# Gates of the last block read from their stage, key searches beside the query projection, two more projections in three rounded products

### Which function is being tuned?

```python
def layer(h, i):
    zin = rms_norm(h, norm1_g[i]) @ w_in[i]                       # 1024 -> 2816
    y = concat([rglru_mixer(zin[:1024]), rwkv7_mixer(zin[1024:])])  # 512 + 512
    h = h + y @ w_out[i]                                          # output projection
    h = h + peer_ffn(rms_norm(h, norm2_g[i]))
    return h + (p[i] @ ple_w[i]) * sigmoid(rms_norm(h, norm3_g[i]) @ ple_gate[i])   # last projection

def peer_ffn(x):
    q = (x @ wq).reshape(tokens, 8, 2, 128)                       # query projection
    s = einsum('thsc,hskc->thsk', q, keys)                        # 16 score rows of 128 keys per token
    top_s, top_i = top_k(s, 16)                                   # key search
    best, c = top_k(top_s[:, :, 0, :, None] + top_s[:, :, 1, None, :], 16)
    e = top_i[:, :, 0][c // 16] * 128 + top_i[:, :, 1][c % 16]    # 128 experts per token
    gate = softmax(best)
    hid = einsum('td,tkd->tk', x, u[e])
    return einsum('tk,tkd->td', gate * gelu(hid), v[e])
```

### What does the change do?

Three things change.

The gates of block 2 are no longer written to HBM. `gate_d` is 256 columns wide (`ST`), `weigh` multiplies 256 columns from the loaded gates and 128 columns straight from `stage`. The buffers of the v stage that lay over `stage` move elsewhere.

The key search (parts 0 to 4) of the gathered group and of dense block 0 goes beside the query projection: after each pair of query tiles PE makes their scores (`early_scores`), and DVE searches them (`early`, `later`) between two evictions. The keys are loaded a second time for that (`k2`). In the u stage the routing steps stand in a table `STEPS`, cut finer (`chosen` in halves), with 12 routing pairs for blocks 1 and 2 and the hot pairs at 13, 33 and 53 rather than 18, 36 and 54. The turn of the decode inputs (`turn_d`) moves into the u stage, after slice 3. The first dotted row comes with pair 5 rather than 6.

The output projection and the `h` part of the last projection are made of three rounded products, as the query projection was. ACT makes the rounded weights and inputs, POOL the low weights, POOL and DVE the low inputs. In the last projection the square sums stand after the first tile.

```diff
+ST = DT - BLK
-HEAD_PAIRS, ROUTE_PAIRS, HOT_PAIRS = 8, 10, 8
+ROUTE_PAIRS, HOT_PAIRS = 12, 8
+HOT_AT = [13, 33, 53]
+ROWS_FROM = 5
+STEPS = {
+    1: (["1:5"], ["1:6"]), 2: (["1:7"], ["1:8"]), 3: (["1:c0a"], ["1:c0b"]), 4: (["1:c1a"], ["1:c1b", "1:9"]),
...
     # SP
-                sp_.wait_ge(gmat_out, (L + 1) * NB * GB)
-                for q in range(8):
-                    sp_.dma_start(gate_d[:, 16 * q:16 * q + 16, (NB - 1) * BLK:DT], stage[:, 16 * q:16 * q + 16, :]).then_inc(gate_saved[q // 2], 16)
...
-                    sp_.wait_ge(gate_saved[n // 32], (L + 1) * 32 * NB)
+                    sp_.wait_ge(gate_saved[n // 32], (L + 1) * 32 * (NB - 1))
     # POOL
+                pool.wait_ge(yh_ready, L * YS + 1)
+                tt(yl[0], ymix[:, 0:NT, :], yh[:, 0:NT, :].bitcast(F32), ALU.subtract).then_inc(yl_ready, 1)
+                for n in range(2):
+                    low_weight(L, OUT_0, n, n, ul, uh)
...
+                low_weights(L, PLE_0, PLE_T, wl1, wh1)
     # PE, output projection
-                tile(0, 0, ymix, range(NT), 0, False, closes=False)
+                for n in range(2):
...
+                    for k in range(NT):
+                        one_pass(2 * n, uh[n], k, yh[:, k, :], k == 0, False)
...
+                for n in range(2):
+                    for k in range(NT, KD):
+                        pe.wait_ge(yh_ready, L * YS + k - NT + 2)
+                        for lhs in (uh, ul):
+                            one_pass(2 * n, lhs[n], k, yh[:, k, :], False, False)
...
     # PE, query projection
-                    split_tile(L, 1, IN_T, n, uh, ul, qh, ql)
+                    split_tile(L, 1, Q_0, n, uh, ul, qh, ql)
                     if n == 0:
                         square_sum(1, 3 * L + 1, KD - 1, 4)
-                    elif n == 8:
+                    elif n % 2 == 0:
+                        early_scores(n // 2 - 1)
+                    if n == 8:
                         turn_x()
     # PE, last projection
-                    tile(j, j, pT, [KD, KD + 1], 4 + 2 * j, False)
-                    if n == 0:
+                    for k in range(2):
+                        last = one_pass(4 + 2 * j, wslot[:, j, :, :], KD + k, pT[:, k, :], k == 0, k == 1)
+                    last.then_inc(side_done, 1)
+                    if n == 1:
                         for k in range(KD):
                             square_sum(2, 3 * L + 2, k, 2)
-                        pe.wait_ge(hg_ready, (L + 1) * KD)
-                    elif n == 1:
                         pe.wait_ge(rms_ready, L * 3 + 3)
-                    tile(j, j, xn, range(KD), 2 * j, True)
+                    pe.wait_ge(high_ready, L * TILES + PLE_0 + n + 1)
+                    for w, (lhs, x_, ready) in enumerate(((wh1, g_high, yh_ready), (wh1, g_low, yl_ready), (wl1, g_high, None))):
...
     # ACT
+                av(yh[:, 0:NT, :], ymix[:, 0:NT, :], ACT.Copy).then_inc(yh_ready, 1)
+                for n in range(2):
+                    high_weight(L, OUT_0, n, uh)
                 av(sp[:, 12:13], epst[:, 0:1], ACT.Sqrt)
...
                 for k in range(KD):
+                    av(gh[:, k, :], h[:, k, :], ACT.Copy, scale=small_of("n3", k)).then_inc(yh_ready, 1)
                     square(2, k)
     # DVE
+                def early(j):
+                    dve.wait_ge(es_done, L * PH + j + 1)
...
                 for n in range(2, Q_T):
                     query(n)
+                    (later if n % 2 else early)(n // 2 - 1)
...
-                    tt(wf[n % 2], gf[n % NV], gs[n % NV], ALU.mult).then_inc(w_ready, 1)
+                    tt(wf[n % 2][:, 0:ST], gf[n % NV][:, 0:ST], gs[n % NV], ALU.mult)
+                    tt(wf[n % 2][:, ST:DT], gf[n % NV][:, ST:DT], stage[:, n, :], ALU.mult).then_inc(w_ready, 1)
...
                 for k in range(KD):
-                    ts(xn[:, k, :], h[:, k, :], small_of("n3", k), None, ALU.mult).then_inc(hg_ready, 1)
+                    dve.wait_ge(yh_ready, L * YS + NT + k + 2)
+                    stt(gl[k // NT][:, k % NT, :], h[:, k, :], small_of("n3", k), gh[:, k, :].bitcast(F32), ALU.mult, ALU.subtract).then_inc(yl_ready, 1)
```

More of the change, by code:

```diff
@@ L586, in _ @@
                         load_v(n + 2)
-                    if n == NV and L + 1 < DEPTH:
-                        back = slice(CN["eye"], CN["eye"] + D)
-                        sp_.dma_start(cn[:, back], const[:, back]).then_inc(const_in, 16)
                 def ple_tile(n):
@@ L636, in _ @@
                 pool.dma_start(wkv_out[L, 1], sts).then_inc(stored, 16)
+                for n in range(2, OUT_T):
+                    low_weight(L, OUT_0, n, n % 2, ul, uh)
                 for n in range(Q_T):
@@ L693, in split_tile, with one_pass, y_low, g_high @@
                 last.then_inc(tile_done, 1)
+            def one_pass(bank, lhs, k, rhs, first, last):
+                for a in range(2):
+                    done = mm(ps[:, bank + a, 0:HALF], lhs[:, k, :], rhs[:, a * HALF:(a + 1) * HALF], start=first, stop=last)
+                return done
+            def y_low(k):
+                return yl[k // NT][:, k % NT, :]
+            def g_high(k):
+                return gh[:, k, :]
+            def g_low(k):
+                return gl[k // NT][:, k % NT, :]
             def wide(bank, lhs, rhs):
@@ new lines, in _ @@
+                for n in range(2):
[3 more added lines that the diff above has]
+                            one_pass(2 * n, lhs[n], k, yh[:, k, :], False, False)
+                for n in range(2):
+                    for k in range(NT, KD):
+                        pe.wait_ge(yl_ready, L * YS + k - NT + 2)
+                        last = one_pass(2 * n, uh[n], k, y_low(k), False, k == KD - 1)
+                    last.then_inc(tile_done, 1)
@@ L953, in turn_x, with early_scores @@
                     last.then_inc(xt_done, 1)
+                def early_scores(j):
+                    pe.wait_ge(q_free, L * Q_T + 2 * j + 2)
+                    if j == 0:
+                        pe.wait_ge(keys_in, L * 32 + 16)
+                    elif j >= 2:
+                        pe.wait_ge(es_read, L * PH + j - 1)
+                    for w in range(4):
+                        q, at = 2 * j + w // 2, (G0, 0)[w % 2]
+                        last = mm(ps[:, 4 + j % 2, w * P:(w + 1) * P], qT[:, q, at:at + BLK], k2[:, q, :], start=True, stop=True)
+                    last.then_inc(es_done, 1)
                 for n in range(Q_T):
@@ L1313, in _ @@
                 av(rk, ps[:, 6, 0:QT], ACT.Sqrt, bias=epst[:, 1:2], scale=1.0 / HD).then_inc(std_out, 1)
+                for k in range(NT, KD):
+                    act.wait_ge(y_ready, L * NT + k - NT + 1)
+                    av(yh[:, k, :], ymix[:, k, :], ACT.Copy).then_inc(yh_ready, 1)
                 for k in range(OUT_T):
+                    if k + 2 < OUT_T:
+                        high_weight(L, OUT_0, k + 2, uh)
                     act.wait_ge(out_free, L * OUT_T + k + 1)
@@ L1904, in route @@
                         dve.drain()
-                    elif part in (1, 2):
-                        for q in range((part - 1) * n // 2, part * n // 2):
-                            mi(ti[:, q, 0:8].bitcast(U32), tv[:, q, 0:8], src(q))
-                            last = mr(key(q), tv[:, q, 0:8], src(q), NEG)
-                        if part == 2 and order == 2:
-                            last.then_inc(scd_read, 1)
+                    elif part[0] == "1":
+                        for q in share(4):
+                            mi(ti_[:, q, 0:8].bitcast(U32), tv_[:, q, 0:8], src(q))
+                            mr(key(q), tv_[:, q, 0:8], src(q), NEG)
@@ L1969, in route @@
                         dve.drain()
-                        chosen(0)
+                    elif part[0] == "c":
+                        chosen(int(part[1]), "ab".index(part[2]))
                     else:
-                        chosen(1)
                         dve.wait_ge(gexp, L * 5 + order)
@@ new lines, in _ @@
+                    if pair == 0:
+                        early(PH - 1)
+                    for step in early_steps:
+                        route(step)
+                    if is_hot:
+                        hot(b, 4 * (i - ROUTE_PAIRS))
+                        hot(b, 4 * (i - ROUTE_PAIRS) + 1)
+                    for d in range(first, middle):
+                        weigh_row(d)
+                    low_u(2 * pair + 1)
+                    if pair == 0:
+                        later(PH - 1)
@@ L2051, in low_v @@
+                    for step in late_steps:
+                        route(step)
+                    if is_hot:
+                        hot(b, 4 * (i - ROUTE_PAIRS) + 2)
+                        hot(b, 4 * (i - ROUTE_PAIRS) + 3)
+                    for d in range(middle, end):
+                        weigh_row(d)
                 def low_v(n):
                     dve.wait_ge(vh_ready, L * NK + n + 1)
-                    if n == 2:
```

(1 more changed line is left out.)

345 lines of the change are left out of this document (193 added, 152 removed), and 3 rows, old and new, of the table STEPS.

### What did one profiled run look like?

One profiled execution on the slowest core, in us unless ns is written; L12 is line 12 of the kernel. 1 busy time (PEld: TensorE's weight loads), 2 busy tenths in 40 slices (PEclk: granted clock), 3 DMA queues, 4 the chain that ended last, 5 costly groups with the idle time before them and its releaser, 6 DMA issues.

```text
span 3923.4 us, 65352 instructions
## 1 busy us (share of the span) xinstructions
PE 3634.0 (93%) x24642; PEld 3264.6 (83%) x24642; DVE 2873.5 (73%) x6232; ACT 1665.5 (42%) x3091; POOL 924.4 (24%) x742
## 2 busy tenths in 40 slices
PE   8889998898989799999998999989989897999998
PEld 8868898898989688888897778989989896888887
DVE  5765328998889588888367643299988895888883
ACT  4332123393938433333233222234839393333331
POOL 3200040232323233333032001312323242333320
PEclk9997999999999899999998879999999998999999
DMA  3200135789897999999121002357898989999971
GB/s 121 60 2 2 57 108 188 255 279 338 272 333 266 330 390 381 381 376 363 61 81 49 2 5 65 115 200 265 285 329 281 323 286 352 385 380 378 379 289 63
DMA packets 544663, 890.19 MB, mean 227 GB/s; under 512 B 37824, under 2 KB 361952, under 8 KB 543584
## 3 DMA queue, kind: packets, MB, share of 16 engines
q1 hardware_dynamic: 344896, 461.76, 33.6%
q0 software_dynamic: 92416, 336.17, 24.3%
q10 hardware_dynamic: 107040, 88.10, 6.7%
HBM read 778.21 MB, written 107.67 MB: 226 GB/s over the span
## 4 chain that ended last, share of the span: by engine, by line
PE 69%; DVE 13%; DMA 6%; ACT 5%; issue 2%; SPq 2%; ACTq 1%; DVEq 1%; POOL 1%
PE ps L1054 27%; PE ps L691 10%; PE ps L675 7%; PE ps L978 6%; DMA expert_inputs<-m 5%; PE ps L981 3%; PE ps L1015 3%; DVE m L1996 2%; ACT m L1376 2%; PE ps L814 2%; DVE m L2007 2%; PE ps L698 1%; SPq L558 1%; PE ps L667 1%; PE ps L824 1%
## 5 line engine op out<-in xcount | busy, mean ns | idle before, releaser
L1054 PE MATMUL ps<-m,m 128*128 128x512 f32 x4608 | 1067.9, 394 | 52.6 <-DVE m L2067 26.6
L1054 PEld LDWEIGHTS ps<-m,m 128*128 128x128 f32 x4608 | 869.0, 189 | 251.2 <-issue 53.2
L978 PE MATMUL ps<-m,m 128*128 128x384 f32 x4096 | 833.2, 346 | 14.1 <-ACT m L1349 13.7
L978 PEld LDWEIGHTS ps<-m,m 128*128 128x128 f32 x4096 | 723.9, 192 | 20.6 <-ACT m L1349 20.0
L652 POOL DMA_INDIRECT m<-in_u,m x320 | 354.3, 1107 | 1056.4 <-DVE m L2007 876.9
L1445 ACT ACTIVATE m<-m 128x1024 fp32r<-128x1024 f32 x256 | 271.5, 1061 | 701.3 <-PE ps L1054 655.2
L652 POOL DMA_INDIRECT m<-in_v,m x320 | 359.9, 1125 | 783.1 <-DVE ps L2079 556.0
L981 PE MATMUL ps<-m,m 128*128 128x384 f32 x2048 | 454.6, 344 | 93.7 <-DVE m L1996 93.3
L691 PE MATMUL ps<-m,m 128*128 128x272 f32 x3648 | 465.6, 289 | 7.8 <-ACT m L1120 4.6
L691 PEld LDWEIGHTS ps<-m,m 128*128 128x128 f32 x3648 | 460.0, 188 | 11.4 <-issue 5.4
L981 PEld LDWEIGHTS ps<-m,m 128*128 128x128 f32 x2048 | 370.7, 193 | 106.8 <-DVE m L1996 106.7
(11 more groups left out here) (272 smaller groups left out, 3965.4 us busy)
## 6 DMA issues: line engine op xcount, KB each, us to landing
m<-in_ut SPq DMA_DIRECT2D x512, 256.0 KB, 5.3
m<-in_v SPq DMA_DIRECT2D x256, 512.0 KB, 6.3
expert_inputs<-m ACTq DMA_DIRECT2D x256, 192.0 KB, 4.3
m<-gate_matrix SPq DMA_DIRECT2D x256, 192.0 KB, 5.2
m<-expert_inputs SPq DMA_DIRECT2D x256, 192.0 KB, 7.1
gate_matrix<-m ACTq DMA_DIRECT2D x32, 1024.0 KB, 14.2
m<-in_w_in SPq DMA_DIRECT2D x44, 512.0 KB, 3.9
m<-in_wq SPq DMA_DIRECT2D x32, 512.0 KB, 3.8
```

The lines of the kernel that those rows point to most:

```text
L978: mm(ps[:, j, 0:DT], uh[j][:, k, :], x_[:, k, :], start=(k == 0 and x_ is xh), stop=False)
L1054: last = mm(ps[:, 2 * t + a, :], lhs[s][:, t * BLK:(t + 1) * BLK], rhs[s][:, a * 512:(a + 1) * 512], start=(n + w == 0), stop=(n == NK - 1 ...
```

### What were the times without the change?

| | us |
|---|---|
| median of 3 runs | 3923.88 (3923.38 to 3925.37) |
| the profiled execution | 3925.24 |
| its span | 3923.4 |
| PE busy | 3634.0 (93%) |
| DVE busy | 2873.5 (73%) |
| ACT busy | 1665.5 (42%) |
| POOL busy | 924.4 (24%) |

### What happened to the run time?

The edit saved 2.2% of the run time.

The changed kernel takes 3839.37 us (median of four runs, 3827.59 to 3842.05) against 3924.11 for the kernel before beside it: a ratio of 0.9776, 95% interval 0.9759 to 0.9792. That is faster, inside the range, and 35 us above the forecast of 3804. The profiled execution took 3837.35, its span is 3835.6.

What follows compares the result with a forecast made beforehand. PE bounds the projections and v stage, DVE the u stage's head, with a hole between u and v stages. Savings of 59.9 us per layer, 119.8 in all, from 3925.2 give 3805.4; median 1.4 lower: 3804, range 3760 to 3842 (own 3785 to 3828).

Steps and rivals of the forecast that it cites:

- the output projection: Three rounded products there save 7.4 us per layer, bounds 4 and 10.4; its first two tiles lose 0.5.
- the query projection: Key searches beside it lose 4 us per layer, bounds 1 and 8, without new waits on DVE.
- the gates: Block 2's gates taken from stage: the 26.56 us hole between u and v stages becomes 3.9; 24 saved per layer.
- the second multiplication of the v stage: Splitting weigh in two adds 0.14 us per slice, 18 per layer on DVE, hidden by PE.
- the 1.3: Part of the 2.8 us per layer lost to PE's lower clock behind the hole, taken as saved; not if 4 us suffices.
- the u stage, 30 forecast: Moved key searches and finer routing steps save 30 us per layer there, 23 and 7; bounds 15 and 40.
- the head: U stage up to the first hot pair: 120.4 us of DVE work, 130 with waits, DVE setting the pace; 23 saved.
- the prediction's own sign of being wrong: The forecast is wrong if the first hot pair comes later than 140 us after slice 0; about 130 was expected.
- The last two pairs: Last two routing pairs of blocks 1 and 2: chosen in halves saves 3.5 us per block, bounds 0 and 5.
- Two added pairs per block: Pairs moved from the head of the u stage into blocks 1 and 2, costing 8.30 us each.
- The second rival: Transfers, not DVE, hold the u stage's routing pairs with gate writes: 15 saved rather than 30, 3834 us; chance 0.1.
- the last projection: Rounded products save 2.5 us per layer; bounds 3 lost (lower clock while PE crawls) and 8 saved; reciprocal starts at 24.

Runs made afterwards that it cites:

- the run with even steps: The changed kernel with the routing steps of dense blocks 1 and 2 spread evenly over their twelve pairs: 3802.43 us.
- the thin writes: The changed kernel with the gate writes of blocks 0 and 1 cut to a sixteenth of their bytes (most gates wrong): 3784.00 us.
- both gone: Changed kernel with even steps, 16-pair head, square sums between the last projection's high products, half gate writes, those writes cut to an eighth: 3708.92 us.
- the head with 16 pairs: The changed kernel with 16 pairs rather than 13 before the first hot pair and none after the last: 3788.85 us.
- the fastest one: Changed kernel with even steps, 16-pair head, interleaved square sums, half gate writes, and dotted rows moved from routing pairs of blocks 1 and 2 to hot pairs: 3694.88 us.

### Why the prediction came out as it did

**Right:** the output projection (7.4; a tile takes 6.36 and its square sum, and the first two tiles lost 0.35 where 0.5 was taken); the query projection (2.7 lost, bounds 1 and 8, DVE busy 59.33 of 109.54 and no new wait on it); the gates. The hole is 3.92, as summed from the earlier trace rows:

```profile
1301.20 4.97 PE L1134 MATMUL ps<-m,m 128*128 128x512 f32 x14 [3.92 <-DVE m L2191]
```

and the second multiplication of the v stage is hidden (DVE 477.88 of 531.90; it adds 8.7 us, where 18 were taken). Behind the hole the granted clock is low once more:

```profile
1301.20:1306.20 5.00, 5.00 (x15) 4.02 (x16) 4.83 (x9) 2.22 (x3) 1.20 (x1) 0.68 1.02 389
...
3196.47:3201.47 5.00, 5.00 (x12) 3.98 (x13) 4.83 (x9) 2.22 (x3) 1.19 (x1) 0.50 1.04 398
```

In layer 0, 15 records take 5.00 where the v stage's mean of 531.90 / 2306 makes them 3.5. So 1.5 of the 2.8 stayed, and the 1.3 taken for saved was saved. In layer 1 there are only 12 records, at 0.50, the same as in the first 5.00 us behind the hole of the kernel before: at least 2.2 stayed there. The 1.3 was right in one layer of two. The sentence of the Trainium skill ("TensorE: Matmul & The Clock Gate", Part 1) on holes holds: a hole of 4 us was enough here.

**Wrong: the u stage, 30 forecast and 11.4 measured.** Two terms of it were mis-sized.

The first is the head: 130 forecast, 140.1 measured. A first hot pair later than 140 was the prediction's own sign of being wrong, and it is just met. The mechanism was right (DVE busy 126.72 and still setting the pace). But the work was 6.3 more than the 120.4 of the sum; 2.8 of it is `chosen`, whose three instructions add up to 34.4 us in halves and to 31.6 whole, and which the sum took at no extra cost. And the waits and drains are 13.4, where 130 leaves 9.6 for them: one wait of 1.45 for the first row, and one that the sum did not name, 4.12 ahead of the first hot instruction, while PE turns the chosen experts and ACT copies them (3.25 in the kernel before). The last 1.2 us of this wait lie in the first hot pair:

```profile
634.43 1.22 DVE L2135 CUSTOM_DVE_ANT_0 m<-m,ps 128x1024 f32<-128x1024 f32 x1 [1.45 <-DMA m<-in_u,m]
...
721.59 2.14 DVE L2146 TENSOR_SCALAR m<-m,m 128x128 f32<-128x128 f32 x8 [4.12 <-ACT m L1459]
```

Part of that wait is the clock: the last pair of the head takes 16.3, at a granted clock of 0.80, and 13.6 in the run with even steps, which has the same head, at 0.93; the wait is 1.69 there. In the other runs with this head it takes 136.8 to 138.8, so 1 to 3 of the 10 us belong to this execution.

The second is the routing of blocks 1 and 2. The last two pairs were to give 3.5 per block and gave 0.8 (a mean of 29.4 before, 28.6 now): halving `chosen` moved no work out of them. That is 5.5 per layer. Two added pairs per block were priced at 8.30, from a stretch of the earlier trace rows where no gates are written. But a pair with a gate write moves 1.05 (u) + 0.39 (gelu) + 1.05 (gates) + 1.05 (rows) = 3.5 MB, 425 GB/s in 8.32 us, and the DMA engines gave 366. The eight pairs ahead of the last two took 74.4 before (mean of the four blocks), and the ten that stand there now take 92.8. So an added pair costs 9.2: 3.5 per layer. Head 10, last two pairs 5.5, added pairs 3.5: these are the 19 us.

What the writes cost a block as a whole is more than that, since the kernel before paid most of it too: the thin writes show 12.6 per block, and the even steps 7.0 for the cramming. The two overlap, since both gone leave 105.2 and not 101.8.

The second rival, the u stage that gives back less because its routing pairs are held by transfers, names a cause that is there, and its 3834 is near the 3839 measured. But the number is near by luck: the added pairs are 3.5 of the 19 us that are missing per layer, and the head, which the rival left as it was, is 10. The forecast's own range ended at 3828; the time lies inside the stated range only because that reached up to 3842. That transfers hold these pairs could have been read before. The chain that ended last in the kernel before holds the landing of the gelu writes (`DMA expert_inputs<-m`) for 5% of the span, and a window that the prediction did not use shows it as well: the routing pairs of blocks 1 and 2 of layer 0 ahead of their last two, eight each, columns as in the earlier trace rows:

```profile
881.90:955.10 73.20, 69.11 (x388) 66.25 (x386) 63.38 (x253) 24.99 (x49) 18.34 (x16) 1.00 1.05 365
1089.30:1167.30 78.00, 69.20 (x388) 67.93 (x387) 64.73 (x260) 26.29 (x50) 18.72 (x16) 0.98 1.02 345
```

They take 9.15 and 9.75 each and not 8.30, DVE is idle for ten of the 73 us, and the DMA engines are full at 365 and 345 GB/s.

**Wrong in size: the last projection, 2.5 forecast, 0.4 and 1.7 measured.** The order of the head was right (reciprocal 26.0 after the start, 24 said). What was missing is the lower clock while PE crawls, which stood as the bound of 3 lost and came to pass (0.81 above). That the sums are the cause is shown by the run that moved them.

### What carries over to other kernels?

Before steps are spread over more iterations, price an iteration where it will stand, with the bytes that all queues move in it, not by an undisturbed one; a transfer moved to another queue takes its bytes along. A stage that waits for one engine wants more of the other engine's work, so fill it rather than shorten it (the head with 16 pairs took 2.5 us more than with 13). And where rounding makes a matmul engine wait for its inputs row by row, put work that it has to do anyway between the rows.

### What had not been expected of the hardware

- Waits cost PE twice. The twelve pairs of block 1 have the same 581 or 582 records in the changed kernel and in the fastest one, but PE is busy 107.18 in the one, at a granted clock of 0.94, and 100.20 in the other, at 1.00. A third of what the block lost (21.6) is matmuls at the lower level between waits.
- In the last projection the clock fell to 0.81 of full speed over a stretch in which PE was busy 14.31 of 17.92 us, with no long hole, only waits of 0.4 to 0.7 us between rows. The sums in these waits kept it at 1.00.
- The issue of a transfer can stop an engine: 6.17 us of ACT's queue for one gelu write behind a gate write, 0.33 otherwise.
- The scan of layer 1's mixer, whose code is the same, took 193.36 us before and 187.35 after:

```profile
2152.27:2345.63 193.36, 176.44 (x3201) 151.99 (x3201) 106.79 (x295) 50.48 (x120) 0.00 (x0) 0.82 0.01 2
```

```profile
2111.29:2298.64 187.35, 170.02 (x3200) 146.32 (x3201) 106.77 (x295) 50.56 (x120) 0.00 (x0) 0.86 0.01 2
```

DVE and ACT are busy alike; PE is granted 0.86 instead of 0.82. Where the short matmuls of this stage meet the lower clock seems to shift with what ran ahead, and these 6 us belong to no part of the change. What sets it was not tried, and the runs of the changed kernel spread over 14 us.
